# The last block product of the second down projection, taken by token quarter

**Profiler page.** One profiled execution on the slowest core, in us unless ns is written; L12 is line 12 of the kernel. 1 busy time (PEld: TensorE's weight loads), 2 busy tenths in 40 slices (PEclk: granted clock), 3 DMA queues, 4 the chain that ended last, 5 costly groups with the idle time before them and its releaser, 6 DMA issues. The chain is left out here.

```text
span 1954.4 us, 37943 instructions
## 1 busy us (share of the span) xinstructions
PE 1861.1 (95%) x14187; PEld 1796.4 (92%) x14187; DVE 1253.6 (64%) x2129; ACT 755.8 (39%) x1230; POOL 475.8 (24%) x468
## 2 busy tenths in 40 slices
PE   5699999999999999999999989799999999999996
PEld 3699999999989998989899878799999999999996
DVE  5865656656655766576756686766566556656774
ACT  3632232232343333456546554432233223343352
POOL 1234333444300001103113131343343443200000
PEclk8799999999999999999999979799999999999998
DMA  8154454444698885343433421344544444775651
GB/s 288 46 160 137 136 160 152 136 155 140 214 364 295 271 273 187 105 130 89 117 98 104 115 68 55 109 138 153 159 135 147 149 136 153 223 252 166 188 174 65
DMA packets 342559, 310.00 MB, mean 159 GB/s; under 512 B 16994, under 2 KB 290393, under 8 KB 342441
## 3 DMA queue, kind: packets, MB, share of 16 engines
q1 hardware_dynamic: 342285, 308.43, 50.3%
q10 hardware_dynamic: 164, 0.09, 0.0%
HBM read 236.69 MB, written 71.87 MB: 158 GB/s over the span
## 5 line engine op out<-in xcount | busy, mean ns | idle before, releaser
L794 PE MATMUL banks<-xo,woh 128*128 128x272 f32 x4928 | 830.7, 290 | 39.8 <-DVE xo L1626 21.8
L794 PEld LDWEIGHTS banks<-xo,woh 128*128 128x128 f32 x4928 | 706.3, 191 | 42.5 <-issue 22.9
L794 PE MATMUL banks<-xo,wol 128*128 128x272 f32 x2464 | 519.7, 291 | 0.0
L837 PE MATMUL banks<-xr,woh 128*128 128x272 f32 x2464 | 413.5, 289 | 3.2 <-DVE ada L1752 1.6
L794 PEld LDWEIGHTS banks<-xo,wol 128*128 128x128 f32 x2464 | 392.4, 190 | 0.0
L837 PEld LDWEIGHTS banks<-xr,woh 128*128 128x128 f32 x2464 | 347.9, 188 | 16.7 <-issue 14.3
L1643 DVE TENSOR_TENSOR pp<-pp,banks 128x544 f32<-128x544 f32 x220 | 154.6, 719 | 182.1 <-PE banks L794 181.8
L837 PE MATMUL banks<-xr,wol 128*128 128x272 f32 x1232 | 254.8, 288 | 0.0
L727 PE MATMUL banks<-hh,mwh 128*128 128x384 f32 (+1 forms) x600 | 206.1, 343 | 10.3 <-DVE mwl L1621 7.3
L727 PE MATMUL banks<-hh,mwl 128*128 128x384 f32 (+1 forms) x600 | 196.6, 328 | 0.0
L727 PE MATMUL banks<-hl,mwh 128*128 128x384 f32 (+1 forms) x600 | 196.5, 328 | 0.0
(11 more groups left out here) (234 smaller groups left out, 2016.9 us busy)
## 6 DMA issues: line engine op xcount, KB each, us to landing
ws<-in_w_ffn_up SPq DMA_DIRECT2D x88, 512.0 KB, 5.7
araw<-hidden SPq DMA_DIRECT2D x154, 272.0 KB, 4.1
aiD<-in_w_ada SPq DMA_DIRECT2D x112, 256.0 KB, 4.6
ws<-in_w_in SPq DMA_DIRECT2D x51, 512.0 KB, 4.0
hidden<-xt SPq DMA_DIRECT2D x88, 272.0 KB, 2.4
wq<-in_w_ffn_down SPq DMA_DIRECT2D x88, 256.0 KB, 3.3
wsum<-wq SPq DMA_DIRECT2D x44, 512.0 KB, 3.0
ws<-wsum SPq DMA_DIRECT2D x176, 128.0 KB, 2.5
```

Source lines behind the costliest of these rows:

```text
L794: mm = pe.matmul(pair(j)[:, h, :], w[:, s, P * k:P * (k + 1)], x_operand(h, j, x)[:, k, :], start=(k == 0 and a == 0), stop=(k == 3 and a ...
L837: mm = pe.matmul(ps[4 * (q % 2) + 2 * m + h][:, 0:HB], l[:, down_slot(s), c0 + P * m:c0 + P * (m + 1)], xr[:, x_slot(n), x, HB * h:HB * (h ...
```

**Old kernel.**

| what | value |
|---|---|
| median of 3 runs (lowest to highest) | 1956.76 us (1955.96 to 1957.34) |
| the profiled execution's own time / its span | 1956.22 us / 1954.4 us |
| mean granted clock | 0.976 of full speed |
| PE busy / DVE busy / ACT busy | 1861.1 us (95%) / 1253.6 us (64%) / 755.8 us (39%) |
| PE matmuls of the down projections, `woh` high / low moving part and `wol` | 413.5 us (x2464) and 254.8 us (x1232) |

**Task.**

```python
def layer(...):                       # x: 1024 prompt tokens and 8 sequences of 8 samples, 1024 channels
    x = x + 0.5 * g1 * swiglu(modulate(rms_norm(x, ln1), sh1, sc1), w_f1_up, w_f1_down)
    x = x + gm * mix(modulate(rms_norm(x, ln_mix), shm, scm))
    x = x + 0.5 * g2 * swiglu(modulate(rms_norm(x, ln2), sh2, sc2), w_f2_up, w_f2_down)   # D_FF = 2816
...
y = x * rsqrt(mean(x * x, -1) + EPS) * ln_final      # closes the trunk
```

**Change tried.** In the second projection only, the last block product (sub-blocks 12 and 13) is cut by tokens instead of by channels: sub-block 12 computes 272 of the 544 tokens for all four channel tiles, sub-block 13 the other 272. A step there holds the weights of one depth tile for all four channel tiles and runs 12 matmuls instead of 24, so the block takes 22 steps instead of 11 (`STEPS` is 77 and 88), and the weights are loaded and split once for each token quarter. Row tiles 4 and 5 (tokens 512 to 767) are complete after sub-block 12 and are normed at steps 80 and 82; tiles 6 to 8 come after the last step. The residual of a quarter is four pieces of 272 columns instead of two of 544.

```diff
-def sub_of(t):
-
-    return t // KB
-
-
-RES_AT = [[] for _ in range(NSTEP + 2)]
-for _q in range(NSUB):
-    _end = (KB * _q + KB - 1) // 2 + 2
-    _items = [(_q, _i, _d) for _i in range(2) for _d in range(len(DOWN[_q // 2][2]))]
-    for _n, _it in enumerate(_items):
-        RES_AT[min(_end + _n // 2, NSTEP + 1)].append(_it)
+LAST_T = 12 * KB
+STEPS = (NSTEP, NSTEP + KB)
+X_AT += [[]] * KB
+X_LOAD += [[]] * KB
+
+
+def sub_of(which, t):
+
+    return 12 + (t - LAST_T) // NF if which and t >= LAST_T else t // KB
+
+
+def by_token_quarter(which, q):
+
+    return which == 1 and q >= 12
+
+
+def sub_end(which, q):
+
+    return LAST_T + NF * (q - 11) if by_token_quarter(which, q) else KB * (q + 1)
+
+
+RES_AT = [[[] for _ in range(_n + 2)] for _n in STEPS]
+for _w in range(2):
+    for _q in range(NSUB):
+        _items = [(_q, _i, _d) for _i in range(2) for _d in range(2 if by_token_quarter(_w, _q) else len(DOWN[_q // 2][2]))]
+        for _n, _it in enumerate(_items):
+            RES_AT[_w][min((sub_end(_w, _q) - 1) // 2 + 2 + _n // 2, STEPS[_w] + 1)].append(_it)
...
-FINAL_AT = {57: 0, 58: 1, 62: 2, 63: 3}
+FINAL_AT = {57: 0, 58: 1, 62: 2, 63: 3, 80: 4, 82: 5}
...
+                quarters = by_token_quarter(which, sub_of(which, 2 * s))
+                kind = DOWN[6 if quarters else s // KB][1]
                 if isinstance(kind, int):
                     sp.wait_ge(s_wst, 16 * NF * (which + 1))
                 for a in range(2):
-                    m, k = divmod(2 * (s % KB) + a, KB)
+                    m, k = (a, s % KB) if quarters else divmod(2 * (s % KB) + a, KB)
...
-                for s in range(DRING, NSTEP):
+                for s in range(DRING, STEPS[which]):
...
-            for t in range(FINAL_TAIL, NX):
+            for t in range(4, NX):
...
-                for s in range(NSTEP):
+                for s in range(STEPS[which]):
                     pe.wait_ge(d_wlo, NSTEP * which + s + 1)
                     for t in (2 * s, 2 * s + 1):
-                        q, k = divmod(t, KB)
+                        q = sub_of(which, t)
+                        if by_token_quarter(which, q):
+                            k, part = divmod((t - LAST_T) % NF, 2)
+                            halves, bank = (q - 12,), 4 * (q % 2) + 2 * part
+                        else:
+                            k, part = t % KB, 0
+                            halves, bank = (0, 1), 4 * (q % 2)
                         n = KB * (q // 2) + k
-                        if q % 2 == 0:
+                        if q % 2 == 0 and part == 0:
                             pe.wait_ge(d_alo, NXT * which + n + 1)
-                        if k == 0:
+                        if k == 0 and part == 0:
                             down_start(which, q)
                         c0 = 256 * (t % 2)
                         for m in range(2):
                             for a, (l, x) in enumerate(((woh, 0), (woh, 1), (wol, 0))):
-                                for h in range(2):
-                                    mm = pe.matmul(ps[4 * (q % 2) + 2 * m + h][:, 0:HB], l[:, down_slot(s), c0 + P * m:c0 + P * (m + 1)],
+                                for h in halves:
+                                    out = ps[bank + (m if len(halves) == 1 else 2 * m + h)][:, 0:HB]
+                                    mm = pe.matmul(out, l[:, down_slot(s), c0 + P * m:c0 + P * (m + 1)],
                                                    xr[:, x_slot(n), x, HB * h:HB * (h + 1)],
                                                    start=(k == 0 and a == 0), stop=(k == KB - 1 and a == 2))
...
-                dests = DOWN[q // 2][2]
-                dh, th = dests[d]
-                k, b = 4 * dh + 2 * (q % 2) + m, 4 * (q % 2) + 2 * m
+                quarters = by_token_quarter(which, q)
+                if quarters:
+                    last, dh, th = d == 1, d, 1
+                    k, b = 2 * m + d, 4 * (q % 2) + 2 * m + d
+                else:
+                    dests = DOWN[q // 2][2]
+                    last, (dh, th) = d == len(dests) - 1, dests[d]
+                    k, b = 4 * dh + 2 * (q % 2) + m, 4 * (q % 2) + 2 * m
                 gain = (2, 8)[which] * KT + k
-                dve.wait_ge(d_m, NPT * which + KB * (q + 1))
+                dve.wait_ge(d_m, NPT * which + sub_end(which, q))
                 if NRES * which + 2 * q:
                     dve.wait_ge(s_xacc, NRES * which + 2 * q + (m if th else 0))
                 if th == 0:
@@ -1819,19 +1848,24 @@
                     ins = dve.scalar_tensor_tensor(out=xs, in0=PS[:, b:b + 2, 0:HB], scalar=ada[:, gain, 0:1], in1=xs, op0=ALU.mult, op1=ALU.add)
                 else:
                     t, n1 = rt[:, dh, :], HB - NS
-                    step.put(dve.tensor_tensor(seqs(t), seqs(ps[b + 1][:, n1:HB]), ada[:, gain, 1:9].unsqueeze(2).broadcast_to([P, NSEQ, TSEQ]),
-                                               ALU.mult))
+                    with_samples = not quarters or q == 13
+                    if with_samples:
+                        step.put(dve.tensor_tensor(seqs(t), seqs(ps[b if quarters else b + 1][:, n1:HB]),
+                                                   ada[:, gain, 1:9].unsqueeze(2).broadcast_to([P, NSEQ, TSEQ]), ALU.mult))
                     for h, w in ((0, HB), (1, n1)):
-                        xs = xT[:, k, HALF + HB * h:HALF + HB * h + w]
-                        dve.scalar_tensor_tensor(out=xs, in0=ps[b + h][:, 0:w], scalar=ada[:, gain, 0:1], in1=xs, op0=ALU.mult, op1=ALU.add)
-                    step.sync()
-                    ins = dve.tensor_tensor(xT[:, k, SEQ:TOK], xT[:, k, SEQ:TOK], t, ALU.add)
-                if d == len(dests) - 1:
+                        if not quarters or h == q - 12:
+                            xs = xT[:, k, HALF + HB * h:HALF + HB * h + w]
+                            ins = dve.scalar_tensor_tensor(out=xs, in0=ps[b if quarters else b + h][:, 0:w], scalar=ada[:, gain, 0:1], in1=xs,
+                                                           op0=ALU.mult, op1=ALU.add)
+                    if with_samples:
+                        step.sync()
+                        ins = dve.tensor_tensor(xT[:, k, SEQ:TOK], xT[:, k, SEQ:TOK], t, ALU.add)
+                if last:
                     ins.then_inc(s_xacc, 1)
 
...
-                    for item in RES_AT[s]:
+                    for item in RES_AT[which][s]:
                         down_residual(which, *item)
```

More of the change, by code:

```diff
@@ L124 @@
           if _s < 2 * X_LEAD else [_s + X_LEAD] if _s + X_LEAD < NXT else [] for _s in range(NSTEP)]
-def sub_of(t):
-    return t // KB
-RES_AT = [[] for _ in range(NSTEP + 2)]
-for _q in range(NSUB):
-    _end = (KB * _q + KB - 1) // 2 + 2
-    _items = [(_q, _i, _d) for _i in range(2) for _d in range(len(DOWN[_q // 2][2]))]
-    for _n, _it in enumerate(_items):
-        RES_AT[min(_end + _n // 2, NSTEP + 1)].append(_it)
+LAST_T = 12 * KB
[14 more added lines that the diff above has]
+            RES_AT[_w][min((sub_end(_w, _q) - 1) // 2 + 2 + _n // 2, STEPS[_w] + 1)].append(_it)
 ADA_AT = [2, 7, 13, 17, 19, 24, 29, 35, 40, 45, 51, 56, 62, 67]
-ADA_SUB = [sub_of(2 * _s + 1) for _s in ADA_AT]
+ADA_SUB = [sub_of(0, 2 * _s + 1) for _s in ADA_AT]
 ADA_HIGH = [_n in (4, 13) for _n in range(len(ADA_AT))]
@@ L602, in load_weights @@
                 raw = down_raw(s)
-                kind = DOWN[s // KB][1]
+                quarters = by_token_quarter(which, sub_of(which, 2 * s))
+                kind = DOWN[6 if quarters else s // KB][1]
                 if isinstance(kind, int):
@@ L860, in down @@
                     if t is not None:
-                        pe.wait_ge(s_xacc, NRES + 2 * sub_of(2 * s + 1))
+                        pe.wait_ge(s_xacc, NRES + 2 * sub_of(which, 2 * s + 1))
                         final_turn(t)
@@ L1833, in down @@
                 combine_later = (NB - 1, NB * which)
-                for s in range(1, NSTEP):
+                for s in range(1, STEPS[which]):
                     for n in X_AT[s]:
@@ L1872, in down @@
                     mix_lo(0)
-                for at in (NSTEP, NSTEP + 1):
-                    for item in RES_AT[at]:
+                for at in (STEPS[which], STEPS[which] + 1):
+                    for item in RES_AT[which][at]:
                         down_residual(which, *item)
```

**Outcome.** About level: a run takes 0.20% more time than it did.

The kernel with the change takes 1961.76 us (median of 14 runs, 1957.99 to 1964.41); the kernel before, run beside it, takes 1957.05 us. The ratio is 1.0020, 95% interval 1.0012 to 1.0028: 3.9 us longer, 2.3 to 5.5, which is just on the edge of 0.2%. The ratio is near the quotient of the means of all runs; the two medians alone would give 1.0024. The profiled execution took 1959.09 us with a span of 1957.3 us (before: 1954.4 us), at a mean granted clock of 0.977.

The account below looks back on a forecast made before the run. TensorE bounds the kernel until its last matmul, then a 20.8 us serial tail. Transposes 1.9 plus waits 2.2 and 2.2 minus 3.9 won in the tail give 2.4 us longer: 1959.2 us, range 1955.5 to 1962.3.

Parts of the forecast that it names:

- within 0.2%: Whole kernel: time stays within 0.2% of the kernel before; chance 0.70.
- Two of five norms leave the tail: Serial tail behind the last matmul: two of five tile norms go, 4.7 us; longer residual leaves 3.9 us won.
- The transposes move between the matmuls: TensorE's path in the last pass: transposes of tiles 4 and 5 move between the matmuls, adding 1.9 us.
- At the start of the pass VectorE's residual work delays two splits: Start of the last pass: sub-block 11's residual on VectorE makes TensorE wait 0.45 and 1.8 us, 2.2 us.
- Behind each norm VectorE is late for the next split: At tiles 4 and 5: VectorE, bound to a norm, splits weights late; 1.2 and about 1.0 us, 2.2 us.
- The lag compounds: Last pass: each late split delays the next slot and weight load, 2.5 us more waiting, kernel ends at 1961.7 us.
- Without any waiting: Last pass: if TensorE never waited, the kernel would take 1954.8 us.
- slower by over 0.2%: Whole kernel: it gets slower than the kernel before by over 0.2%; chance 0.26.
- The rival that short steps cost throughput: Last pass: weights loaded and split twice hold a short step's cadence above 1.5 us throughout; no chance given.
- The rival that the norms inside the pass are all that loses: Last pass: short steps are harmless; quarters without inner norms would be 0.4 us longer than before; no chance given.

Follow-up runs that it names:

- both edits: Against the change: residual pieces of sub-block 11 at steps 70 to 73, norms of tiles 4 and 5 four steps behind their transposes; 1955.65 us, ratio 0.9989.

**Why the prediction was right.**

The forecast was 1959.2 us, 2.4 us longer than before, in a range of 1955.5 to 1962.3, most likely within 0.2%. The kernel took 1961.76 us against 1957.05 before, ratio 1.0020 (1.0012 to 1.0028).

**The main cause.** Let the pass be the last block product, from the rounding of the weights of step 69 to the first residual piece behind the last matmul, and the tail what follows to the end of the span. The change shortens the tail by 4.4 us (20.7 to 16.3) and lengthens the pass by 7.1 us (33.1 to 40.2). Of these 7.1 us, 5.2 are four gaps in which TensorE waits for a weight split (the low part of a weight tile) that VectorE makes late, behind residual pieces or a norm, 1.6 are the transposes of two row tiles, and the remaining 0.3 are not placed. That the waits are due to program order and not to the work as such is shown: with four residual pieces moved some steps later in VectorE's order, and two norms taken two steps later in ScalarE's and VectorE's, all work kept, the waits were gone and the kernel took 1955.65 us against 1958.70 for the kernel before beside it, by the ratio 2.2 us less (0.9989, 0.9980 to 0.9998).

Point by point:

- *Two of five norms leave the tail, 4.7 us, less 0.8 us for a longer residual.* Right in kind; the residual of four shorter pieces grew by only 0.4 us (2.77 us from its start to the transposes, against 2.37), so 4.4 us were won in place of 3.9.
- *The transposes move between the matmuls, 1.9 us.* 1.6 us: in the pass a set of eight holds the matmuls for 0.79 us, less than its share of 0.93 us in the old tail (3.71 us for four sets).
- *At the start of the pass VectorE's residual work delays two splits, 0.45 and 1.8 us.* Right in mechanism; this was the term most too small. The gaps were 1.36 and 1.67 us, 3.0 in place of 2.2. The two counts come out if the residual begins as soon as TensorE has finished sub-block 11, at about 1900.6. In the trace it began at 1901.44, since VectorE was still working off splits left over from the norm of tile 3. The trace of the kernel before shows the same delay, 0.7 us behind ScalarE's rounding at 1900.59; the forecast had read the pieces of the sub-block ahead of it instead:

```profile
1901.27 0.22 DVE L1822 TENSOR_TENSOR rt<-banks,ada 128x64 f32<-128x64 f32 x1
```

With those four pieces spread over later steps the kernel took 1958.55 us, level with the 1958.70 of the kernel before beside it. The forecast had put the short lead down to the four slots of the weight ring; with the same four slots the waits were gone, so the order gave it.

- *Behind each norm VectorE is late for the next split, 1.2 and 1.0 us.* Right: the gaps were 1.41 and 0.81 us, together the 2.2 us forecast. At tile 4 the split came 6.1 us behind the start of the transposes, as forecast, and was wanted at 4.7 instead of 4.9. What the forecast leaves out is that ScalarE, too, stands at its squares and rounds no weight for 5 us. With the norms two steps later in both orders the kernel took 1958.92 us (before: 1958.70) and these two waits were gone.
- *The lag compounds, with 2.5 us more of waiting.* It did not in the profiled execution: from 1908.6 us on VectorE catches up, and ScalarE waits 0.86 us for TensorE in each short step up to the first norm. The median, 1961.76 us, came out at the 1961.7 named for this case, but this mechanism is not in the trace.
- *Without any waiting, 1.9 us shorter than before.* The kernel without the waits was 2.2 us shorter by the timed ratio and 2.6 us by pass and tail.

Pass and tail came out at +2.7 us in the profiled execution, against a forecast of +2.4. Against the forecast the terms are off by -0.3 us (transposes), +0.8 (waits at the start), 0.0 (waits behind the norms), +0.3 (not placed) and -0.5 (tail), so that the sum is this close is partly luck: misses cancel. The timed ratio says +3.9 us with an interval that holds both; where the 1.2 us between the profiled execution and the ratio lie, no run here shows. With 3.9 us the outcome stands on the edge of 0.2%, and neither "within 0.2%" nor "slower by over 0.2%" is decided by it.

The rival that short steps cost throughput because weights are loaded and split twice fell: a short step takes 1.49 us, a long one 3.01. The rival that the norms inside the pass are all that loses fell too: with the quarters alone and all five norms in the tail the loss was 4.1 us by the ratio (2.4 to 5.9), no less than the 3.9 us with two of them inside.

**What to carry to other kernels.**

Halving the work of a step halves the lead, in time, of an engine that prepares a fixed number of steps ahead; go through everything else in that engine's program order and compare each block of it with that lead, here two steps of 1.5 us against 3.3 us of residual and splits. An instruction that waits for the other end of the pipeline (a norm that needs transposes just issued) also blocks everything behind it on its engine, here the rounding of weights on ScalarE and the splits on VectorE, so place it some steps later; two were enough here, and other distances were not tried. And compare stages from a common marker when single executions differ by more, before that marker, than the change is worth.

**What the runs showed of the hardware that was not expected.**

TensorE's granted clock differed in the tail between kernels whose TensorE did the same there. After an idle 2.81 us the transposes of tiles 6 to 8 took 2.84 us for 24 at a granted clock of 1.00 (1944 to 1947 us) in the kernel with the change; with both edits they took 4.51 us, after the same idle time:

```profile
1942.50 4.51 PE L897 MATMUL banks<-cst,xT 128*128 128x128 f32 x24 [2.81 <-DVE xT L1867]
```

The granted clock was then 0.80 from 1942 to 1944 and 0.56 from 1944 to 1947, near the lower of the two levels, 1.2 GHz. What it cost differed too. With both edits the first norm came 6.15 us behind the first residual piece (1939.73 to 1945.88) against 5.91 with the change (1940.97 to 1946.88). With the quarters alone, where the clock was already at 0.50 from 1941 to 1943, at the start of the transposes, it was 6.77 us; there the clock was back at 1.00 from 1945 to 1947, with only transposes on TensorE. What decides between these cases, no run here shows.

The profiled executions reach the last pass 4.5 us apart (1900.59 to 1905.13) with the same program up to there, more than the change costs. Part of it is there by the middle of the token mixing: one and the same matmul on the `ones` tile starts at 937.63 us before and at 940.13 in the kernel with both edits. What makes it was not tried.
